# Retention: the state update of the sample sequences in one f32r pass per key half

## What was changed

The 64 sample tokens are taken as two groups u of four sequences (32 tokens each), and each group gets a tile of its own in which the four blocks of 32 rows hold the products that are wanted: for u = 0 the rows of `kst` are k high, k low, k high, zero, and those of `vst` v high, v high, v low, zero (for u = 1 the first two blocks and the last two are the other way round). One f32r pass per key half then gives all three products of the split. The mask becomes `seqcol_four`, whose rows repeat every 32. k and v of the samples are loaded once instead of twice, their transposes give 64 rows, and ScalarE writes the blocks one by one; VectorE subtracts block by block, GpSimd zeroes four blocks once.

```diff
+        "seqcol_four": (i[:, None] % (NS // 2) // DS == np.arange(DB)[None, :] % (DB // 2)).astype(f),
...
-        kks, vvs = sb(ctx, "r_kks", [P, NK, 2, NS], F32), sb(ctx, "r_vvs", [P, NV, 2, NS], F32)
-        kts = sb(ctx, "r_kts", [P, RDK], F32R)
+        kks, vvs = sb(ctx, "r_kks", [P, NK, NS], F32), sb(ctx, "r_vvs", [P, NV, NS], F32)
+        kst = sb(ctx, "r_kst", [P, 2, RDK], F32R)
+        sb(ctx, "room_kst", [P, P], F32)
...
-        vhi, vlo = sb(ctx, "r_vhi", [P, RDV], F32R), sb(ctx, "r_vlo", [P, RDV], F32R)
+        vst = sb(ctx, "r_vst", [P, 2, RDV], F32R)
...
+        quarters = [slice(i * NS // 2, (i + 1) * NS // 2) for i in range(4)]
...
-                    for dst, src in ((qs[:, :, :], qk_in[1][h]), (kks[:, :, 0, :], qk_in[1][RH + h]),
-                                     (kks[:, :, 1, :], qk_in[1][RH + h]), (vvs[:, :, 0, :], vg_in[1][h][:, 0:NV, :]),
-                                     (vvs[:, :, 1, :], vg_in[1][h][:, 0:NV, :])):
+                    for dst, src in ((qs[:, :, :], qk_in[1][h]), (kks[:, :, :], qk_in[1][RH + h]),
+                                     (vvs[:, :, :], vg_in[1][h][:, 0:NV, :])):
...
-                        last = nc.tensor.transpose(v_ps[:, k * P:(k + 1) * P], vT_in(k), ident[:, :])
+                        last = nc.tensor.transpose(v_ps[0:r, k * P:(k + 1) * P], vT_in(k), ident[:, :])
...
-                        nc.tensor.matmul(sb_ps[:, k, :], ktm[:, x % 2, cols], vhi[:, :], start=True, stop=False)
-                        last = nc.tensor.matmul(sb_ps[:, k, :], ktm[:, x % 2, cols], vlo[:, :], start=False, stop=True)
+                        last = nc.tensor.matmul(sb_ps[:, k, :], ktm[:, x % 2, cols], vst[:, 2 * c // NCH, :], start=True, stop=True)
...
-                    nc.scalar.activation(vhi[:, :], v_ps[:, :], ACT.Copy).then_inc(v_ev, 1)
+                    for u in range(2):
+                        for rows in quarters[0:2]:
+                            last = nc.scalar.activation(vst[rows, u, :], v_ps[quarters[u], :], ACT.Copy)
+                    last.then_inc(v_ev, 1)
                     act.wait_ge(k_t, n + 1)
-                    nc.scalar.activation(ktf, k_ps[NS:P, :], ACT.Copy, scale=rcol[NS:P, h, 1:2])
-                    nc.scalar.activation(kts[:, :], k_ps[:, :], ACT.Copy, scale=rcol[:, h, 1:2]).then_inc(k_ev, 1)
+                    nc.scalar.activation(ktf, k_ps[0:NS, :], ACT.Copy, scale=rcol[0:NS, h, 1:2])
+                    for u, own_rows in enumerate(quarters[0:2]):
+                        for rows in (own_rows, quarters[2 + u]):
+                            last = nc.scalar.activation(kst[rows, u, :], k_ps[own_rows, :], ACT.Copy, scale=rcol[own_rows, h, 1:2])
+                    last.then_inc(k_ev, 1)
...
-                    nc.scalar.activation(ktm[:, x % 2, :], kts[:, :], ACT.Copy,
+                    nc.scalar.activation(ktm[:, x % 2, :], kst[:, 2 * (x % NCH) // NCH, :], ACT.Copy,
...
-                nc.gpsimd.memset(vlo[NS:P, :].bitcast(F32), 0.0).then_inc(zeroed, 1)
-                pool.wait_ge(zeroed, 1)
+                for u in range(2):
+                    nc.gpsimd.memset(vst[quarters[3 - u], u, :].bitcast(F32), 0.0)
+                    nc.gpsimd.memset(kst[quarters[3 - u], u, :].bitcast(F32), 0.0).then_inc(zeroed, 1)
+                pool.wait_ge(zeroed, 2)
...
-                    nc.vector.tensor_tensor(vlo[0:NS, :], vs, vhi[0:NS, :], ALU.subtract).then_inc(halves, 1)
+                    for u, rows in enumerate(quarters[0:2]):
+                        last = nc.vector.tensor_tensor(vst[quarters[2 + u], u, :], vs[rows, :], vst[rows, u, :], ALU.subtract)
+                    last.then_inc(halves, 1)
                     dve.wait_ge(k_ev, n + 1)
-                    nc.vector.tensor_tensor(kts[NS:P, :], ktf, kts[NS:P, :], ALU.subtract).then_inc(halves, 1)
+                    for u, rows in enumerate(quarters[2:4]):
+                        last = nc.vector.tensor_tensor(kst[quarters[1 - u], u, :], vs_ktf[rows, 0:RDK], kst[rows, u, :], ALU.subtract)
+                    last.then_inc(halves, 1)
```

More of the change, by code:

```diff
@@ L897, in _, with turn @@
                 dma_wait(pe, early, 3)
-                def turn(n, sums, kT_in, vT_in):
+                def turn(n, sums, kT_in, vT_in, r=P):
                     wait(pe, v_ev, n)
                     for k in range(NV):
-                        last = nc.tensor.transpose(v_ps[:, k * P:(k + 1) * P], vT_in(k), ident[:, :])
+                        last = nc.tensor.transpose(v_ps[0:r, k * P:(k + 1) * P], vT_in(k), ident[:, :])
                     last.then_inc(v_t, 1)
@@ L909, in turn @@
                     for k in range(NK):
-                        last = nc.tensor.transpose(k_ps[:, k * P:(k + 1) * P], kT_in(k), ident[:, :])
+                        last = nc.tensor.transpose(k_ps[0:r, k * P:(k + 1) * P], kT_in(k), ident[:, :])
                     last.then_inc(k_t, 1)
@@ L917, in turn_samples @@
                 def turn_samples(h, sums):
-                    dma_wait(pe, samples_in, 5 * (h + 1))
-                    turn(samples_turn(h), sums, lambda k: kks[:, k, :, :].rearrange("p a t -> p (a t)"),
-                         lambda k: vvs[:, k, :, :].rearrange("p a t -> p (a t)"))
+                    dma_wait(pe, samples_in, 3 * (h + 1))
+                    turn(samples_turn(h), sums, lambda k: kks[:, k, :], lambda k: vvs[:, k, :], NS)
                 def scores(n, sums, qT_in, kT_in, r):
@@ L1000, in _ @@
                 dma_wait(pe, consts, 3)
-                pe.wait_ge(zeroed, 2)
+                pe.wait_ge(zeroed, 3)
                 pe.wait_ge(paired, 1)
@@ L1028, in _ @@
                         turn_samples(h, sums)
-                        scores(samples_turn(h), sums, qs, kks[:, :, 0, :], NS)
+                        scores(samples_turn(h), sums, qs, kks, NS)
                 sample(STEPS - 1)
@@ L1051, in samples_by_tokens @@
                     nc.scalar.activation(vs, v_ps[0:NS, :], ACT.Copy)
-                    nc.scalar.activation(vhi[:, :], v_ps[:, :], ACT.Copy).then_inc(v_ev, 1)
+                    for u in range(2):
+                        for rows in quarters[0:2]:
+                            last = nc.scalar.activation(vst[rows, u, :], v_ps[quarters[u], :], ACT.Copy)
+                    last.then_inc(v_ev, 1)
                     act.wait_ge(k_t, n + 1)
-                    nc.scalar.activation(ktf, k_ps[NS:P, :], ACT.Copy, scale=rcol[NS:P, h, 1:2])
-                    nc.scalar.activation(kts[:, :], k_ps[:, :], ACT.Copy, scale=rcol[:, h, 1:2]).then_inc(k_ev, 1)
+                    nc.scalar.activation(ktf, k_ps[0:NS, :], ACT.Copy, scale=rcol[0:NS, h, 1:2])
[3 more added lines that the diff above has]
+                    last.then_inc(k_ev, 1)
                 def queries_high(h):
-                    dma_wait(act, samples_in, 5 * (h + 1))
+                    dma_wait(act, samples_in, 3 * (h + 1))
                     wait(act, cr_mm, NCH * h)
@@ L1111, in _ @@
                 dma_wait(act, consts, 3)
-                act.wait_ge(zeroed, 2)
+                act.wait_ge(zeroed, 3)
                 for t in range(STEPS):
@@ L1182, in queries_low @@
                     last.then_inc(q_own, 1)
-                nc.gpsimd.memset(vlo[NS:P, :].bitcast(F32), 0.0).then_inc(zeroed, 1)
-                pool.wait_ge(zeroed, 1)
+                for u in range(2):
+                    nc.gpsimd.memset(vst[quarters[3 - u], u, :].bitcast(F32), 0.0)
+                    nc.gpsimd.memset(kst[quarters[3 - u], u, :].bitcast(F32), 0.0).then_inc(zeroed, 1)
+                pool.wait_ge(zeroed, 2)
                 nc.gpsimd.memset(qm[:, :, :].bitcast(F32), 0.0).then_inc(zeroed, 1)
-                pool.wait_ge(zeroed, 2)
+                pool.wait_ge(zeroed, 3)
                 for t in range(STEPS):
@@ L2414, in constants @@
         sp.dma_start(rcol[:, :, 0:5], A["rcol"].rearrange("h p n -> p h n")).then_inc(early, 16)
-        for dst, src in ((rq, A["rq"].rearrange("h p n -> p h n")), (ones, A["ones"]), (seqcol, A["seqcol_twice"])):
+        for dst, src in ((rq, A["rq"].rearrange("h p n -> p h n")), (ones, A["ones"]), (seqcol, A["seqcol_four"])):
             sp.dma_start(dst[:], src).then_inc(consts, 16)
```

## The program it belongs to

```
s_new[b, h] = gamma_h**8 * s0[b, h] + sum over the 8 tokens j of  (k_j * tail_j)^T v_j      (256 x 512)
out[b, h]   = intra-chunk part + q s0[b, h]
```

## Where the time went without the edit

| | us |
|---|---|
| median of 3 runs | 2132.25 (2130.79 to 2140.04) |
| the profiled execution | 2139.35, its span 2137.6 |
| TensorE busy in the span | 2031.3 (95%), ScalarE 890.2 (42%), VectorE 1295.4 (61%) |
| retention, 554.0 to 845.5 | 291.5, of it TensorE busy 267.32, mean granted clock 0.94, DMA 275 GB/s |

### One profiled run, no edit

The page is one execution under the profiler, slowest core; times in us unless marked ns, Lnnn a source line. Parts: engine busy times, 40 slices in busy tenths (PEclk is TensorE's granted clock), DMA queues, the critical chain, the costliest instruction groups (busy, mean ns, idle before and its releaser), DMA issues. The chain is left out here.

```text
span 2137.6 us, 40735 instructions
## 1 busy us (share of the span) xinstructions
PE 2031.3 (95%) x14070; PEld 1854.1 (87%) x14070; DVE 1295.4 (61%) x1929; ACT 890.2 (42%) x1947; POOL 384.3 (18%) x554
## 2 busy tenths in 40 slices
PE   6999999999899997999889999999999999977998
PEld 6999999999777776788789999999999999956887
DVE  7755899776456567333234767675767676685422
ACT  6221212233344455223244555554555555465331
POOL 0200000000122221000000434343434333350000
PEclk9999999999999998999999999999999999998999
DMA  4433333332688798244522333333333333285331
GB/s 134 132 103 103 93 101 104 111 112 78 200 289 267 253 313 294 84 128 138 152 73 56 82 94 93 84 85 85 83 93 96 94 82 86 65 257 150 116 126 40
DMA packets 386859, 274.10 MB, mean 128 GB/s; under 512 B 117609, under 2 KB 342601, under 8 KB 386601
## 3 DMA queue, kind: packets, MB, share of 16 engines
q1 hardware_dynamic: 338806, 242.77, 38.6%
q10 hardware_dynamic: 47850, 28.76, 4.5%
HBM read 184.59 MB, written 86.88 MB: 127 GB/s over the span
## 5 line engine op out<-in xcount | busy, mean ns | idle before, releaser
L1586 PE MATMUL p3acc_ps<-xn2hi,p3whi 128*128 128x272 f32 x1536 | 461.6, 301 | 6.3 <-ACT p3mid L1789 3.7
L1586 PE MATMUL p3acc_ps<-xn2lo,p3whi 128*128 128x272 f32 x1536 | 445.9, 290 | 0.0
L1586 PE MATMUL p3acc_ps<-xn2hi,p3wlo 128*128 128x272 f32 x1536 | 445.5, 290 | 0.0
L269 PE MATMUL p1ps<-x1hi,w1hi 128*128 128x272 f32 x1288 | 373.0, 290 | 4.7 <-issue 3.1
L269 PE MATMUL p1ps<-x1hi,w1lo 128*128 128x272 f32 x1288 | 372.8, 289 | 0.0
L269 PE MATMUL p1ps<-x1lo,w1hi 128*128 128x272 f32 x1288 | 371.8, 289 | 0.0
L1586 PEld LDWEIGHTS p3acc_ps<-xn2hi,p3whi 128*128 128x128 f32 x1536 | 292.6, 190 | 7.7 <-issue 7.3
L1586 PEld LDWEIGHTS p3acc_ps<-xn2lo,p3whi 128*128 128x128 f32 x1536 | 292.8, 191 | 0.2
L1586 PEld LDWEIGHTS p3acc_ps<-xn2hi,p3wlo 128*128 128x128 f32 x1536 | 292.2, 190 | 0.0
L269 PEld LDWEIGHTS p1ps<-x1hi,w1hi 128*128 128x128 f32 x1288 | 243.3, 189 | 5.0 <-issue 5.0
L269 PEld LDWEIGHTS p1ps<-x1hi,w1lo 128*128 128x128 f32 x1288 | 243.7, 189 | 0.0
(11 more groups left out here) (330 smaller groups left out, 4289.9 us busy)
## 6 DMA issues: line engine op xcount, KB each, us to landing
w1raw<-in_ret_w_in SPq DMA_DIRECT2D x48, 512.0 KB, 5.0
p3raw<-in_ssm_w_in SPq DMA_DIRECT2D x48, 512.0 KB, 4.5
ret_vg<-y1out SPq DMA_DIRECT2D x32, 512.0 KB, 3.2
r_vg<-ret_vg SPq DMA_DIRECT2D x32, 512.0 KB, 5.3
r_sin<-in_state_ret SPq DMA_DIRECT2D x32, 512.0 KB, 6.5
out_ret_sample<-r_sout ACTq DMA_DIRECT2D x32, 512.0 KB, 6.6
s_cr<-sums SPq DMA_DIRECT2D x64, 256.0 KB, 3.4
ret_qk<-y1out SPq DMA_DIRECT2D x16, 512.0 KB, 3.7
```

Source lines behind the costliest of these rows:

```text
L269: last = nc.tensor.matmul(bank[:, 2 * at + i, 0:HB], w[s][:, idx, k, :], x[:, idx, k, i * HB:(i + 1) * HB], start=(k == 0 and j == 0), sto ...
L1586: last = nc.tensor.matmul(pr_ps[:, n % 2, 0:TB], wt[:, j % 2, k, :], x[:, k, b * TB:(b + 1) * TB], start=(k == 0 and i == 0), stop=(k == K ...
```

## A guess before measuring

TensorE was taken to set steady retention steps, weight loads early head 3, ScalarE's copies the head changes. From 2139.35: +11.5 copies, +6.5 clock, -8.2 steps, -0.9, -0.3, -1.1 give +7.5, 2146.9; stated 2146.5, range 2131 to 2153.

## Measured

Change in run time: +0.48%.

The changed kernel takes 2141.07 us (median of 17 runs, 2136.66 to 2146.59) against 2132.25 us for the kernel before (17 runs beside it, 2122.24 to 2140.04): a ratio of 1.0048 on record, 95% interval 1.0035 to 1.0061 (the quotient of the two medians is 1.0041). It is a little slower, by just less than the 0.5% at which I had drawn the line. The forecast was 2146.5, with 2131 to 2153 as the range and "slower by over 0.5%" as the likeliest case.

What follows compares the result with a forecast made beforehand.

Steps and rivals of the forecast that it cites:

- the clock did not hold: Rival at the four head changes: the clock holds, 3.26 us saved per fall, 2133.8 with none; chance 0.27.
- the copies were not cheap: Rival on ScalarE: a 32-partition copy costs 0.204 us, giving 2129.4 with two falls, 2122.9 with none; chance 0.09.
- the steps did shrink: Rival in steady steps: the next state's load sets the step, the 8.2 us do not come, 2155; chance 0.06.
- the falls were not longer: Rival at the head changes: longer falls of the clock, up to 2160 us; chance 0.05.
- the transposes took no four passes: Rival on the sample transposes: four passes in place of one, 4.3 us at most, up to 2151; chance 0.03.
- the base: Profiled execution of 2139.35 us, 7.1 above the median shown; the difference taken as likely two falls of the clock, 6.5.
- 11.5: ScalarE's added sample copies, three for v and three for k at 0.48 us: 2.88 per head, 11.5 us over four.
- 0.455 us goes per step: Steady retention steps: two of four sample passes of 0.2275 us each removed, so each step shortens by 0.455 us.
- The term of -8.2: Steps x = 0 to 5 of heads 0 to 2, set by TensorE: 18 x 0.455 = 8.2 us gained.
- the term of +6.5: Head changes: the clock falls at all four, two falls more than in the profiled execution, 6.5 us added.
- 0.9 us off its end and 1.1 off its waits: Head 3: last two steps gain 0.9 us; ScalarE's wait for weights at the change to head 3 goes, 1.1.
- Lost to the wait for the sums: Products x = 6 and 7 at three later head changes: earlier products only lengthen ScalarE's wait, 2 x 0.455 lost per head.

Runs made afterwards that it cites:

- the copies alone: The changed kernel with its one pass per key half issued twice, so the product is counted double: 2151.09 us, ratio 1.0108 to the kernel before.
- the decay first: The changed kernel with VectorE's decay of the next chunk's scores put before the gating of this chunk: 2141.40 us, ratio 1.0065 to the kernel before.
- e8: The changed kernel with five products on TensorE in the stall before the sample scores of each head: 2133.69 us, ratio 1.0013 to the kernel before.
- the last one: The changed kernel, small copies from SBUF, decay before gating, tile making behind sample gating, state's high part before masked copy: 2117.24 us, ratio 0.9947 to the kernel before.
- the pass alone: The kernel before without the second of its two passes per key half, no added copies: 2124.12 us, ratio 0.9978 to the kernel before.

## Afterwards

### Why the prediction was right and wrong

The time lies in the range and 1 us below the forecast's own 2142 to 2150. None of the rivals happened as written: the clock did not hold, the copies were not cheap, the steps did shrink, the falls were not longer and the transposes took no four passes. What failed is the size of terms, and the base. The terms for the rows ahead of head 3 come to +8.4 in the forecast and to +9.5 in the profiles, but by errors that cancel, chiefly these: the copies cost 1.8 us more (by the stalls, 13.3 us for 11.5), the falls 2.7 less, the steady steps gained 3.0 less, and the changes to heads 1 and 2 gained 1.9 where nothing stood. That the sum is so near is luck. The base, the profiled run of before, lies 7.1 us above the median, and that is what carried the forecast to 2146.5: its +7.5, put on the median of 2132.25, is 2139.8.

**What bounds the steps, and the pass.** The pass costs 0.455 us on TensorE, as read from the earlier trace rows, and it went. The step "0.455 us goes per step" failed: 0.265 went. TensorE without a gap in the earlier trace rows says that it is the bound now, not by how much. VectorE's decay ended 0.19 us too late for the shorter step, and that distance stood in the trace of before, in the step of the earlier trace rows whose products start at 582.91:

```profile
583.59 0.28 DVE L1205 TENSOR_TENSOR r_sc<-r_misc,r_dec 128x128 f32<-128x128 f32 x1
...
584.25 0.38 PE L910 MATMUL r_misc<-r_ident,r_qk 128*128 128x128 f32 x2
```

The decay ends 0.96 us behind the first product here and 0.97 in the changed kernel, and the k transposes start 1.34 us behind it here and 1.07 there: 0.27 us was to be had. The term of -8.2 was -4.7. The rest of the table's -5.5 is a late state in head 2, which cost 1.0 us before and 0.2 after, where the forecast had 0.3 for it.

**The copies.** Right in kind and nearly in size. Copies of 32 rows take as long as those of 128. But the rounded copies of v take 0.59 us from one start to the next, not the 0.48 that I took from the first pair in the earlier trace rows; its second pair has the 0.59 (766.50 to 767.09), which I passed over. So a head pays 3.24 us rather than 2.88: 13.0 us where 11.5 stood (by TensorE's stalls 13.3), just above the high bound of 12.5. The estimate of 11.0 from the Trainium skill (ScalarE: Activation LUTs, "What ACT_TABLE_LOAD costs") lies further off, since it lets neighbours overlap.

**The clock.** It fell at all four, as I took it, and a fall whose low stretch lies wholly behind the stall still costs what I read in the earlier trace rows: the ways of 7.11 (the copies alone, head 3) and 7.14 us (the decay first, head 1) stand behind stalls in which the clock was 1.00 to the end. The term failed in its size because the falls of the changed kernel start inside the stall, where TensorE has nothing to do. Windows from the last k transpose to the scores, heads 0 to 3:

```profile
565.12:569.22 4.10, 0.00 (x0) 0.00 (x0) 0.60 (x1) 3.98 (x9) 0.00 (x0) 0.85 0.81 241
631.91:636.80 4.89, 0.00 (x0) 0.00 (x0) 0.00 (x0) 4.75 (x11) 0.00 (x0) 0.94 0.87 319
700.74:705.70 4.96, 0.00 (x0) 0.00 (x0) 0.00 (x0) 4.83 (x11) 0.00 (x0) 0.88 0.89 342
770.54:775.22 4.68, 0.00 (x1) 0.01 (x1) 0.00 (x0) 4.54 (x10) 0.00 (x0) 0.74 0.90 240
```

Mean clocks of 0.85, 0.94, 0.88 and 0.74 put 1.2, 0.6, 1.2 and 2.4 us of low time into these stalls, 5.4 in all, worth 2.7 us at half the clock. The ways show the same: 5.69, 6.84, 6.52 and 5.90 us, together 24.95, against 3.03, 7.13, 7.08 and 3.87 in the profile of before, together 21.11. So the term of +6.5 comes to +3.8, 2.7 less. The 7.2 us by e8's ways are another measure: holding the clock takes away all four falls, and shows the 1.05 us of halves in heads 1 to 3, 3.15 in all, that the low clock had covered. The Trainium skill (TensorE: Matmul & The Clock Gate, Terms) puts the penalty at the throttled time times the share of the clock that is lost; an estimate by it for four stretches of 6.9 us at half the clock is 13.8 us. The run with the clock held shows about half of that; the 2.7 us in the stalls and the 3.15 under VectorE's halves are most of the difference.

**The base.** I read the 7 us between the median and the profiled run of before as two falls of the clock. That was not supported: the kernel before with the clock held at its head changes spreads as widely. The profiled run of before also waited 6.6 us for weights in head 3 (1.14, 2.03, 0.56 and 2.85 us at L2446, two of them in the earlier trace rows), more than any other: the profiles of the other thirteen kernels show 2.1 to 4.7.

**Head 3.** The forecast took 0.9 us off its end and 1.1 off its waits. The changed kernel waits 3.2 us for weights, 3.4 less. The longest waits of the kernel before, of the changed kernel and of the kernel without the pass:

```profile
806.30 2.43 ACT L2446 ACTIVATE w2hi<-w2raw,hn 128x1024 fp32r<-128x1024 f32 x2 [2.85 <-DMA w2raw<-in_ret_w_out]
```

```profile
802.94 1.15 ACT L2458 ACTIVATE w2hi<-w2raw,hn 128x1024 fp32r<-128x1024 f32 x1 [2.25 <-DMA w2raw<-in_ret_w_out]
```

```profile
789.93 1.15 ACT L2445 ACTIVATE w2hi<-w2raw,hn 128x1024 fp32r<-128x1024 f32 x1 [1.75 <-DMA w2raw<-in_ret_w_out]
```

It is tempting to say that the later head change hides the wait, but kernels whose head 3 begins earlier than before's wait as little (the kernel without the pass 3.1 us, the last one 3.6). The row "head 3 and the end of the phase" is 66.75 us in the profile of before, 61.20 in that of the kernel before with products, 61.31 without the pass, and 59.6 to 64.3 in all thirteen others. So about 5.5 of the 5.7 us that head 3 seems to give back belong to the one profiled run of before, and so do most of its 7.1 us above the median; why that run waited longer stays open.

**The products x = 6 and 7.** "Lost to the wait for the sums" did not hold as written. The step of x = 6 shrank like the others. For x = 7, from the first transposes of its step to the start of the stall TensorE takes 7.70, 8.13 and 7.74 us before and 7.65, 7.67 and 8.74 after, in heads 1 to 3: nothing gained in head 1, all of it in head 2, and 1.0 us lost in head 3. There the wait for the sums grew as said, from 1.09 to 1.28; in heads 1 and 2 it vanished (0.96 and 1.48 before). In all three the state's load came late first (0.81, 0.64 and 0.71 us at L1073, none before). Behind the stall the first product of heads 1 and 2 is gained in full, 0.47 us each.

**What was hidden.** GpSimd's fills and the f32 transposes of 64 columns cost nothing that shows: two such transposes take 0.38 us (L912 of the samples), as two of 128 columns do in the run with the decay first. VectorE's 1.09 us of halves lay under the low clock, as said; at the full clock 1.05 us a head shows in heads 1 to 3, near the upper bound rather than the 0.7 that I gave, and none in head 0.

### What to carry to other kernels

A pass taken off the engine that sets a step is worth only the distance to the next chain of that step: read that distance (here 0.265 of 0.455 us) before multiplying. Small copies that stand between PSUM and the engine waiting for its bank cost their full number, whatever their rows (32, 64 or 128 here); empty the bank with one copy each, make the rest from SBUF, and then look at which queue they now stand in, since here the stall moved from ScalarE to VectorE and only the second move paid. A granted clock that falls behind a stall is a cost of its own, and short products in the stall tell it apart from the wait, provided that they end before the wait does. And before a profile is taken as the base of a forecast, the stretch that makes it longer than the median has to be found: here it was mostly the waits for weights, not the clock.

### What the runs showed of the hardware

- Whether the clock falls goes with how long TensorE waits at a head change: in waits of 4 to 5 us twelve times of twelve (the changed kernel, the copies alone, the decay first), at 2.5 us eight of eight, but six of these for a shorter stretch, at 1.1 to 1.4 us five of eight (the kernel before, the pass alone), at 0.6 to 0.8 us two of twelve, both where a longer wait, of 1.6 or 2.2 us, stood beside it; four more such waits of 2.2 us brought none. With three, four or five products in the wait it fell in none of twelve.
- The time of a kernel that does not change follows the mean granted clock of its run: over the 93 runs of the kernel before beside the experiments (spans 2118.5 to 2137.9 us, clock 0.973 to 0.983) a straight line gives 1.6 us for each 0.001 of clock, with a correlation of -0.83; the twelve beside the last experiment alone show none (-0.10). The changed kernel's median clock is 0.972, the kernel before's 0.977.
- VectorE copies 32 rows of 512 from PSUM in 0.69 us each (2.76 for four), and from SBUF in 0.45 to 0.56 (1.81 to 2.25 for four).
